# Between two layers: one weight piece's low part moved to VectorE, and the norm of the later tiles moved to ScalarE

**Trace summary.** One profiled execution on the slowest core, in us unless ns is written; L12 is line 12 of the kernel. 1 busy time (PEld: TensorE's weight loads), 2 busy tenths in 40 slices (PEclk: granted clock), 3 DMA queues, 4 the chain that ended last, 5 costly groups with the idle time before them and its releaser, 6 DMA issues.

```text
span 3047.6 us, 41565 instructions
## 1 busy us (share of the span) xinstructions
PE 2889.9 (95%) x16355; PEld 2467.1 (81%) x16355; DVE 1821.9 (60%) x2188; ACT 1244.7 (41%) x2089; POOL 1425.2 (47%) x1015
## 2 busy tenths in 40 slices
PE   7999987999899999999999999989899999999998
PEld 6877676766689999878777887867789999978877
DVE  4101087544667444588877366769868444478886
ACT  4211165666543322333324487645443322233322
POOL 1311054666334444587851121167534444478870
PEclk9999998999999999999999999989999999999999
DMA  6675473000322232233342233342221332332241
GB/s 235 229 268 220 157 204 105 1 1 28 104 92 84 89 111 96 106 118 118 110 128 96 96 114 105 102 138 63 96 94 66 104 116 89 135 118 87 90 180 62
DMA packets 215312, 346.83 MB, mean 114 GB/s; under 512 B 31910, under 2 KB 124110, under 8 KB 209998
## 3 DMA queue, kind: packets, MB, share of 16 engines
q1 hardware_dynamic: 215118, 344.17, 33.5%
HBM read 259.18 MB, written 84.94 MB: 113 GB/s over the span
## 4 chain that ended last, share of the span: by engine, by line
PE 69%; POOL 12%; DVE 8%; ACT 4%; issue 4%; DMA 2%; SPq 1%; POOLq 0%; ACTq 0%; DVEq 0%
PE psum L1068 19%; PE psum L1260 9%; PE psum L723 8%; POOL d_slot L1200 6%; PE psum L3012 5%; PE psum L726 4%; PE psum L1365 3%; PE psum L1713 3%; PE psum L1242 2%; PE psum L472 1%; PE psum L2668 1%; PE psum L288 1%; PE psum L895 1%; PE psum L2650 1%; PE psum L2651 1%
## 5 line engine op out<-in xcount | busy, mean ns | idle before, releaser
L1260 PE MATMUL psum<-d_slot 128*128 128x512 f32 x2016 | 466.7, 391 | 10.2 <-DVE yacc L1305 5.3
L1260 PEld LDWEIGHTS psum<-d_slot 128*128 128x128 f32 x2016 | 378.5, 188 | 94.1 <-DVE yacc L1305 7.0
L1068 PE MATMUL psum<-AT,w_slot 128*128 128x288 f32 x2688 | 369.1, 296 | 5.5 <-ACT u_s L1445 3.1
L1068 PEld LDWEIGHTS psum<-AT,w_slot 128*128 128x128 f32 x2688 | 362.5, 189 | 5.9 <-POOL w_slot L1033 5.9
L1200 POOL TENSOR_TENSOR d_slot<-down_a,d_slot 128x512 fp32r<-128x512 f32 x168 | 300.1, 1810 | 72.3 <-ACT d_slot L1191 72.1
L723 PE MATMUL psum<-WT,AT 128*128 128x512 f32 (+1 forms) x1296 | 280.2, 375 | 2.4 <-ACT stage L782 2.4
L659 POOL TENSOR_TENSOR WT<-RAW,WT 128x1024 fp32r<-128x1024 f32 (+3 forms) x32 | 100.8, 3177 | 379.1 <-ACT WT L648 379.1
L1068 PE MATMUL psum<-s_hi,w_slot 128*128 128x288 f32 x1344 | 269.0, 295 | 3.3 <-issue 1.7
L723 PEld LDWEIGHTS psum<-WT,AT 128*128 128x128 f32 x1296 | 229.0, 188 | 50.9 <-issue 5.9
L1033 POOL TENSOR_TENSOR w_slot<-RAW,w_slot 128x512 fp32r<-128x512 f32 x112 | 155.8, 1402 | 224.6 <-ACT w_slot L1029 224.6
L1068 PEld LDWEIGHTS psum<-s_hi,w_slot 128*128 128x128 f32 x1344 | 215.4, 188 | 4.1 <-issue 2.1
(11 more groups left out here) (485 smaller groups left out, 5890.5 us busy)
## 6 DMA issues: line engine op xcount, KB each, us to landing
ada_raw<-ada_w SPq DMA_DIRECT2D x20, 2048.0 KB, 8.1
RAW<-ffn_w SPq DMA_DIRECT2D x40, 1024.0 KB, 6.5
hidden<-hid SPq DMA_DIRECT2D x56, 576.0 KB, 3.0
down_a<-hidden SPq DMA_DIRECT2D x48, 512.0 KB, 6.1
RAW<-ffn_w SPq DMA_DIRECT2D x48, 512.0 KB, 7.3
RAW<-w_in_odd SPq DMA_DIRECT2D x5, 2048.0 KB, 7.9
feat_even<-stage SPq DMA_DIRECT2D x36, 256.0 KB, 2.0
x<-mix_x SPq DMA_DIRECT2D x18, 512.0 KB, 2.6
```

The costliest lines, as they stand in the source:

```text
L1068: mm = nc.tensor.matmul(psum[:, bank + b, 0:HB], w_slot[p][:, w, k, :], TOKENS[p][x][:, k, b * HB:(b + 1) * HB], start=(begins and k == 0 ...
L1260: mm = nc.tensor.matmul(psum[:, D_RING[q % 3] + pair % 2, :], slot[:, 0, x, k, pair * P:(pair + 1) * P], slot[:, 1, w, k, :], start=(k == ...
```

**Old kernel.**

| what | us |
|---|---|
| time before, median of 3 runs (lowest to highest) | 3045.15 (3043.16 to 3049.63) |
| the profiled execution's own time / its span | 3049.38 / 3047.6 |
| TensorE matmul busy over the span | 2889.9 |
| stretch of the change, from the barrier to the last unit | about 1652 to 1722 |
| TensorE granted clock, 1652 to 1664 / 1664 to 1673 / 1682.5 to 1694 | 0.71 to 0.72 / 1.00 / 0.73 |

**Computes.**

```python
def rms_norm(x, g):
    xf = x.astype(F32)
    y = xf * lax.rsqrt(jnp.mean(xf * xf, axis=-1, keepdims=True) + EPS)
    return (y * g.astype(F32)).astype(x.dtype)

def modulate(x, g, shift, scale):
    return rms_norm(x, g) * (1 + scale) + shift

def gated_residual(x, y, g, gate):
    return x + gate * rms_norm(y, g)

# end of layer l
xs = gated_residual(xs, sq_relu_ffn(modulate(xs, norm_ffn_pre[l], sh_ms, sc_ms), ffn_w1[l], ffn_w2[l]), norm_ffn_post[l], gt_ms)
# start of layer l + 1
hs = modulate(xs, norm_mix_pre[l], sh_as, sc_as)
... split_cols(h @ w_in, ODD_SIZES)
```

**Patch.** After the barrier VectorE makes the low part of the first weight piece before it makes tile 2's low part; GpSimd makes the other three. Unit 0 no longer waits for a piece's count of its own, and units 1 and 2 wait for GpSimd's first and second piece. For tiles 4 to 8 the scaling by the inverse norm is an activation on ScalarE, right after the tile's sum of squares, and VectorE no longer does it.

```diff
             def unit(u):
                 s, tb = u % 3, u // 4
-                if u < 3:
-                    pe.wait_ge(first_low, u + 1)
-                else:
+                if 0 < u < 3:
+                    pe.wait_ge(first_low, u)
+                elif u:
                     pe.wait_ge(w_low, FIRST + 1)
...
+            def act_norm(t):
+                s = t % 2
+                act.wait_ge(inv_ready[s], end_nth(q, t) + 1)
+                nc.scalar.activation(pass_n(l, t), pass_x(t), ACT.Copy, scale=stats[:, 4 * s + 2:4 * s + 3]).then_inc(normed[s], 1)
...
             for t in range(EARLY, TILES):
                 x_norm(t)
+                act_norm(t)
                 if t + 2 < TILES:
                     y_norm(t + 2)
                 high(t - 1)
...
         def end_gpsimd(pool):
-            for c in range(4):
+            for c in range(1, 4):
...
             barrier(dve, f"mlp {l}")
+            dve.wait_ge(first_high, 1)
+            nc.vector.tensor_tensor(first_part[1][:, :, 0:P], first_raw[:, :, 0:P], first_part_f[:, :, 0:P], ALU.subtract)
             low(2)
             for t in range(EARLY, TILES):
                 residual(t)
                 modulate(t - 1)
-                norm(t)
                 low(t - 1)
```

**Outcome.** Change in run time: +0.24%.

The changed kernel takes 3055.09 us (median of 20 runs, 3047.22 to 3059.89) against 3048.89 us (median of 20 runs, 3042.68 to 3058.04) for the kernel before on the same chips: a ratio of 1.0024, 95% interval 1.0016 to 1.0031, or about 7.3 us (4.9 to 9.4); the two medians themselves lie 6.2 us apart. It is slower, by a little over 0.2%, and clear of the noise.

A forecast was written before the change was run, and what follows sets the result against it. G4, waiting for tile 5's low part behind ScalarE's high copy, was taken to set the end: 3.1 + 2.1 + 3.2 - 5.2 = about +3 us, everything behind following. Forecast 3048 us, 8 in 10 between 3043 and 3053.

The forecast's parts named there:

- taking the norm off VectorE frees nothing: In the loop VectorE waits for ScalarE's high copy anyway, so removing its 0.7 us norm gains no time.
- the delay at G4: G4 starts only when tile 5's low part is done; the summed terms put it about 3 us later.
- Three longer rounds: Loop rounds of tiles 4, 5, 6 ahead of G4: ScalarE's norm adds about 1.05 us each, +3.1 us.
- The residual of tile 4: On VectorE: delayed 2.1 us by the extra piece and its wait, then about 3.2 us lost beside GpSimd's pieces.
- What tile 3's low part and tile 5's residual win back: On VectorE: both now escape the slowdown beside GpSimd's pieces, which takes 5.2 us off the delay.
- the first weight piece on VectorE is not on the path that ends last: G0 should start near 1655.4 instead of 1658.1, but that head start doesn't shorten the path ending last.
- everything behind follows G4, G5: All work after G4 and G5 shifts with them, so about +3 us at G4 carries to the end.
- a busier TensorE keeps its clock: Part of the strongest way to a faster kernel, 3042 us: G4 and G5, 11.40 us at 0.73, need some 2.7 less.
- GpSimd's late first piece: Behind the barrier GpSimd starts at 1655.69, probably because of its semaphore clears.

**Why the prediction was right in its mechanism and wrong in its size.**

**The main cause** of the loss is the norm's place on ScalarE, ahead of the high copy that VectorE waits for. Each round of the loop (residual, sum of squares, high copy, low part, next residual) grew by 1.18 us, from 8.01 us (end of tile 5's residual to end of tile 6's, 1668.74 to 1676.75) to 9.19 us (1669.34 to 1678.53). With the norm put back on VectorE and the weight piece left where the change put it, the kernel took 3046.26 us beside 3046.02 for the kernel before: the whole loss was gone. With the norm made twice on ScalarE the kernel took 3056.99 us beside 3046.42, and with the same activations on ScalarE behind the high copy, unread, 3044.86 beside 3046.42. So it is neither ScalarE's work nor its five instructions, but where they stand in its queue. The norm doesn't make the whole loss by itself, though: with the norm on ScalarE and the weight piece back on GpSimd the kernel took 3048.47 us beside 3046.02, 2.5 us more (ratio 1.0009, 1.0001 to 1.0018), and with both parts 3053.43 beside the same 3046.02. So without the piece the norm costs 2.5 us and with it the whole 7; the 5 us between the two kernels (1.4 to 7.6) come only with both parts together, and what is known of them stands under the open points below.

**Right: taking the norm off VectorE frees nothing.** VectorE's wait for the high copy grew from 1.12 to 2.96 us per round; the norm had been done inside that wait.

**Right, though by a luck of sizes: the delay at G4, the first unit that needs tile 5.** The prediction summed about 3 us; G4 came 2.58 us later behind the first turn, TensorE's first work behind the barrier (33.39 against 30.81 us), and stood at 33.37 in a second profile. Term by term:
- Three longer rounds were put at 3.1 us. A round costs 1.18 us more, not 1.05, because the norm, unlike the sum of squares of the other tile, waits for the statistic just written (0.1 us): 3.5 us.
- The residual of tile 4 was to start 2.1 us late and to lose 3.2 us beside GpSimd, 5.3 in all. It ended 4.2 us later (8.02 us behind the first turn against 3.78): it started 2.2 us late, and lost 2.1. Its first operation started at 1655.53 us, GpSimd's first piece at 1656.07, and it kept its 1.28 us; only the second operation was held up, 3.29 us against 1.23.
- What tile 3's low part and tile 5's residual win back was put at 5.2 us, and the trace confirms that: the low part and the two operations of the residual took 1.23, 1.28 and 1.23 us where they had taken 2.20, 3.41 and 3.30. So 3.5 + 4.2 - 5.2 leaves the 2.5 us seen at G4; the first term was put too low and the second too high, which in part cancelled.

Such a hold-up of whole instructions is what the Trainium skill states in "SBUF — State Buffer", section "SBUF: two separate sides": a VectorE operation with two SBUF inputs and a GpSimd operation that reads SBUF hold the shared port pair for a whole instruction, and the second to start is blocked. The trace agrees: GpSimd's three pieces took between 2.39 and 3.37 us, and the shortest was the last, beside which VectorE ran no such operation; and the held-up VectorE operation ended at 1660.14 us, 1.1 us behind the end of GpSimd's first piece at 1659.04, about its own length.

**Right: the first weight piece on VectorE is not on the path that ends last.** G0 started 2.6 us sooner behind its turn, and with that part alone the time stayed (ratio 1.0001, 0.9993 to 1.0010). That it is free beside the norm on ScalarE isn't shown: there the two parts together cost more than the sum of what each cost alone.

**Wrong: the sum at G4 taken for the change in the total, "everything behind follows G4, G5".** Two things failed in it.
- The starting level: three runs gave 3045.15 us for the kernel before, 20 runs beside the changed kernel 3048.89. That is 3.7 of the 7.1 us between the forecast of 3048 and the measured 3055.09; the other 3.4 are the change itself, 6.2 us between the medians where 2.9 had been added.
- The price of a delayed G4. By letting everything behind follow, the prediction left G4 and G5, the two units that start first when tile 5 is there, at 11.40 us in both kernels, and all that comes after them at one length. In a second profile of the kernel before, with the same wait right ahead of them, they took 8.59 us at a granted clock of 1.00; the 11.40 belonged to an execution with 0.73 there. In both profiles of the changed kernel they took 10.1 us. Counted against the second profile, the last group of units (G8) starts 4.1 us later and not 2.6. With TensorE's waits filled by unread transposes in both kernels, these units took 8.6 us in both, and G8 differed by 3.0 us (53.70 against 50.70).

That a busier TensorE keeps its clock is the direction of the Trainium skill's "TensorE: Matmul & The Clock Gate", section "What's actually happening", by which activity releases the throttle. The trace agrees that far: with the waits filled the stretch from the first turn to G8 ran at a granted clock of 1.00 in both kernels, where it was 0.91 and 0.88 in the two profiles of the changed kernel and 0.87 and 0.93 in those of the kernel before, and the filled waits gave G4 and G5 8.56 us, the unfilled ones 10.13.

**Shown behind G8, and open in its cause: most of the rest.** The two comparisons put the loss at about 7 us (4.9 to 9.4, and 3.4 to 9.7), and up to G8 4.1 show at most. Right behind the last group of units TensorE's clock is lower, too: the start of the second layer's scan, from its first group of matmuls to its second, took 13.2 and 13.3 us at a granted clock of 0.78 and 0.77 in the two profiles of the changed kernel, and 12.1 us at 0.86 and 10.4 us at 1.00 in those of the kernel before, after the same wait of about 2.9 us. Counted from the first turn to the end of that stretch, the changed kernel took 92.0 us in both profiles and the kernel before 89.5 and 85.2: 6.9 us more than the second, 2.5 more than the first. From there to the end the changed kernel took 1306.3 and 1309.8 us and the kernel before 1306.3 and 1305.4, no more apart than two executions of one kernel.

What brings the clock down there is open. With TensorE's waits filled, the stretch took 12.0 us at 0.86 in the changed kernel and 10.4 at 1.00 in the kernel before, and the two lay 4.7 us apart at its end (89.75 against 85.01 us behind the first turn) where their medians lay 5.2 apart. With the weight piece alone it took 12.0 us at 0.86, with the norm alone 10.4 at 1.00. So every profile with the weight piece on VectorE has the lower clock there, which fits that the norm and the piece cost more together than apart; but one of the kernel before has it as well, and no run isolates it. Each row is one execution, so how typical it is isn't shown; over all runs the mean granted clock is lower with the longer loop, 0.9773 (12 runs) against 0.9787 (35 runs) of the kernel before beside it, and 0.9789 against 0.9803 in the filled pair. Nor was it tried whether GpSimd's late first piece, some 4 us behind the barrier, comes from its semaphore clears.

**What to carry to other kernels.**

Before work is moved to an engine that is less busy, look at what the old engine was waiting for while it did that work, and at what stands behind the new place in the other engine's queue: here 0.74 us that filled a wait on VectorE became 1.18 us per round ahead of the very operation that VectorE waited for. And a delay at one unit isn't the delay at the end: here 2.6 us at G4 became about 7 at the end, with TensorE's clock lower in part of what follows. If the work goes to ScalarE all the same, its place in the round has to serve both consumers; behind the high copy the loop was short again but the turns came late. And a row at a reduced clock should be read in a second profile before it carries a sum.

**What the runs showed of the hardware that was not expected.**

The same wait of 1.45 us right ahead of G4, in the same program, left the granted clock at 1.00 in one execution and at 0.73 in another, a difference of 2.8 us in the same 48 matmuls; one turn earlier TensorE had idled 0.50 us in the first of these and 1.69 us in the other. And a VectorE operation that had started 0.54 us ahead of GpSimd's wasn't slowed at all (1.28 us), while the next one took 3.29 us instead of 1.23: beside GpSimd the order of starts decided, not the length of the overlap.
